# A DeltaNet mixer on eight cores: float32 projections, keys one head ahead, 64-column inverse

## The chip, the cores and the metric

The kernel runs on the 8 cores of one Trainium2 chip as one program with other data on each core. The time is that of the slowest core, in microseconds of the device.

## What is computed

A trunk of two layers over 512 tokens of width 1024, in float32. Layer 0 mixes tokens with a gated DeltaNet of 8 heads, layer 1 with windowed attention; each is followed by a squared-ReLU MLP and a gated per-layer embedding. The part that the change touches is the DeltaNet, cut here to its core:

```python
proj = h @ w_in
qkv = silu(causal_depthwise_conv(proj[..., :3072], conv_w))   # 4 taps
q = l2norm(q) * DN_DK ** -0.5;  k = l2norm(k)                 # per head, 128 wide
beta = sigmoid(b_logit); g = -exp(a_log) * softplus(a_logit + dt_bias)
g = cumsum(g) within chunks of 64
a_mat = strict_lower(k_beta @ k.T * decay) + eye
u, w = triangular_solve(a_mat, [v * beta, k_beta * exp(g)])
for each chunk n:
    v_new = u_n - w_n @ state
    o = q_n @ state + a_n @ v_new
    state = state * exp(g_last) + k_n.T @ v_new
return (rmsnorm(o, norm_w) * silu(z)) @ w_out
```

## The kernel before, in words

Every core runs the recurrence of all 8 heads over the tokens that it needs and keeps 128 of them for what follows. The weights of both layers stream from memory as 104 pieces of 1 MB (`load_piece`, queue of SP) through a ring of 15 slots, of which 6 (`wRaw`) are there during the mixer; after the mixer its buffers become the other 9.

The mixer takes the 512 tokens as 4 tiles of 128. `first_norm_*`, `scale_act` and `first_tr_*` normalize and transpose them; the transposed tokens are kept as a high part `aH`, a rest `aL`, and a plain float32 copy `aX` of the last 132 tokens. `gates_*` work out decays. Then `dn_pe`, `dn_act`, `dn_dve` and `dn_pool` issue, each on its engine, first the projections of head 0 and then 10 steps, i = 0 to 9. Step i holds four stages of a software pipeline: head p = i+1 is projected, head a = i gets its decays and Gram matrices, head c = i-1 has its triangular inverse grown, head b = i-2 runs the recurrence (`walk`, `solve`, `update`). The order on every engine is that of the text of `dn_step_pe`, `dn_step_act`, `dn_step_dve` and `dn_step_pool`; semaphores alone tie the engines together, and an instruction that waits holds all behind it on its engine.

A head has four projections (queries, keys, values, gate z), each of 8 units (one unit is one block of 128 rows of the weights). Keys and values span 512 tokens. Their units are three one-pass products in the rounded type, `product` (lines 203 to 205), of split weights `wH`, `wL` and `aH`, `aL`; the splits are made by `prep_hi` (ScalarE), `prep_lo` (VectorE) and `prep_pool` (GpSimd). Queries and z span 132 and 128 tokens and are float32 (`plain`, line 199). `fill(n)` issues the next n units of head p between the small products of the recurrence.

After a projection ScalarE makes four scaled copies (`taps_act`, line 696), GpSimd adds them (`taps_pool`, line 707), ScalarE takes a tanh, VectorE finishes the SiLU (line 729). The 64-token triangular blocks are inverted from 16-wide blocks: these are inverted on VectorE (`blocks_inverse`), pass through memory, and are doubled at three levels by `lower`, `masked`, `corner`, `grown`, `inv_tr` and `inverse`, on 128-wide tiles. `tail` and `os_pool` norm the output of head b, `out_tr` transposes it at the end of a step.

## Time and profile before

| what | us |
|---|---|
| median of 3 runs (lowest, highest) | 604.49 (602.96, 615.53) |
| the profiled execution | 602.72 |
| its span on the slowest core (core 4) | 601.0 |
| spans of the 8 cores | 592.5 to 601.0 |
| PE busy | 510.2 (85%), 2452 matmul records |
| DVE busy | 256.0 (43%) |
| ACT busy | 162.9 (27%) |
| POOL busy | 155.8 (26%) |

PE is TensorE, DVE VectorE, ACT ScalarE, POOL GpSimd, SP the queue that issues the transfers. The span splits at about 322 us: the mixer is before, the MLPs, embeddings and attention are behind it. A float32 product leaves two records of PE, a one-pass product or a transpose one.

### The profile page before, as it was taken

The page shows a single profiled execution, that of the slowest core. Times are in us where ns is not written, and L with a number is a line of the kernel's source. Part 1 is how long each engine was busy: PE and PEld are TensorE (multiplying, and loading weights), DVE is VectorE, ACT ScalarE, POOL GpSimd, SP SyncE. Part 2 cuts the span into 40 slices and gives each one's busy share as a digit, 9 for nine tenths or more (in the row PEclk, how much of TensorE's full clock was granted, in tenths as well). Part 3 has the DMA queues.
Part 4 walks back from the last instruction along what each step waited for, and adds up shares of the span by engine and source line. Part 5 has one row for each costly group of instructions (what it writes and reads, how often), then busy time and mean ns, then how long its engine had stood idle before and what let it go on. Part 6 is the DMA issues. An engine that isn't in the chain of part 4 may idle for free.

```text
span 601.0 us, 7086 instructions; the slowest of 8 cores (592.5 to 601.0 us)
## 1 busy us (share of the span) xinstructions
PE 510.2 (85%) x2452; PEld 329.5 (55%) x2452; DVE 256.0 (43%) x639; ACT 162.9 (27%) x409; POOL 155.8 (26%) x214
## 2 busy tenths in 40 slices
PE   0398869898989898986967999999998958999972
PEld 0367768787878787865643444444444333444420
DVE  0355666877878787677343000000012352110123
ACT  3576524444444443331002000000022032100022
POOL 2527754655555556450001000000001100000000
PEclk9999979999999999999796999999999968999998
DMA  7930424242324242426897999999998847999981
GB/s 194 313 134 1 160 57 142 61 140 62 139 59 143 58 142 58 143 63 212 268 339 274 268 320 334 301 285 310 290 279 280 271 149 192 344 306 339 330 302 25
DMA packets 58195, 121.48 MB, mean 202 GB/s; under 512 B 17648, under 2 KB 30064, under 8 KB 58160
## 3 DMA queue, kind: packets, MB, share of 16 engines
q1 hardware_dynamic: 58160, 121.03, 64.0%
q8 instruction: 20, 0.33, 0.2%
q14 instruction: 15, 0.12, 0.1%
HBM read 117.60 MB, written 3.41 MB: 201 GB/s over the span
## 4 chain that ended last, share of the span: by engine, by line
issue 50%; PE 23%; DVE 15%; DVEq 4%; POOL 2%; ACT 2%; POOLq 1%; DMA 1%; ACTq 0%; SPq 0%
PE psum L199 3%; PE psum L870 3%; PE psum L203 3%; PE psum L205 3%; PE psum L204 3%; DVEq L1106 2%; DVE terms L1104 2%; DVE wL L181 2%; PE psum L884 2%; PE psum L822 1%; DVE half L1107 1%; DVE blk L1107 1%; PE psum L389 1%; PE psum L798 1%; DVE xScaled L1074 1%
## 5 line engine op out<-in xcount | busy, mean ns | idle before, releaser
L199 PE MATMUL psum<-wRawMore,X 128*64 128x512 f32 (+1 forms) x256 | 90.3, 611 | 0.6 <-ACT X L1337 0.3
L1372 POOL TENSOR_TENSOR rs<-ms,small 128x1 f32<-128x1 f32 (+1 forms) x6 | 3.2, 541 | 263.9 <-DVE ms L1365 263.9
L199 PEld LDWEIGHTS psum<-wRawMore,X 128*64 128x64 f32 (+1 forms) x256 | 33.9, 165 | 45.6 <-issue 43.8
L203 PE MATMUL psum<-aH,wH 128*128 128x512 f32 x128 | 55.2, 431 | 0.0
L707 POOL TENSOR_TENSOR tapsQV<-tapsQV 128x128 f32<-128x128 f32 (+3 forms) x48 | 44.5, 941 | 36.2 <-ACT tapsQV L696 33.9
L199 PE MATMUL psum<-wRawMore,Y 128*128 128x512 f32 (+1 forms) x144 | 48.5, 595 | 2.5 <-DMA wRawMore<-in_panels 2.5
L205 PE MATMUL psum<-aL,wH 128*128 128x512 f32 x128 | 50.4, 394 | 0.0
L204 PE MATMUL psum<-aH,wL 128*128 128x512 f32 x128 | 50.0, 391 | 0.0
L707 POOL TENSOR_TENSOR tapsK<-tapsK 128x511 f32<-128x511 f32 (+2 forms) x24 | 35.3, 1486 | 38.0 <-ACT tapsK L696 36.9
L1508 DVE TENSOR_SCALAR hid<-psum 128x512 f32<-128x512 f32 x8 | 5.5, 691 | 92.3 <-PE psum L199 92.3
L199 PE MATMUL psum<-wRaw,X 128*128 128x512 f32 (+1 forms) x112 | 42.0, 595 | 0.0
L199 PE MATMUL psum<-wRaw,Y 128*128 128x512 f32 (+1 forms) x112 | 37.8, 595 | 0.3 <-DMA wRaw<-in_panels 0.3
L696 ACT ACTIVATE tapsQV<-psum,convCols 128x128 f32<-128x128 f32 (+2 forms) x64 | 28.3, 528 | 31.1 <-DVE work L729 31.1
L199 PEld LDWEIGHTS psum<-wRawMore,Y 128*128 128x128 f32 (+1 forms) x144 | 19.8, 163 | 29.7 <-issue 25.9
L199 PE MATMUL psum<-aX,wRaw 128*128 128x132 f32 (+1 forms) x256 | 34.8, 281 | 0.0
L199 PEld LDWEIGHTS psum<-aX,wRaw 128*128 128x128 f32 x256 | 33.0, 196 | 0.9
L1518 ACT ACTIVATE Y<-psum 128x512 f32<-128x512 f32 x8 | 4.8, 597 | 97.3 <-PE psum L1462 97.3
L389 PE MATMUL psum<-ident,xScaled 128*128 128x128 f32 x32 | 6.2, 375 | 24.7 <-ACT xScaled L363 24.7
L205 PEld LDWEIGHTS psum<-aL,wH 128*128 128x128 f32 x128 | 24.0, 188 | 5.4
L181 DVE TENSOR_TENSOR wL<-wRaw,wH 128x384 fp32r<-128x384 f32 (+1 forms) x28 | 25.1, 896 | 3.9 <-ACT wH L171 3.6
L199 PEld LDWEIGHTS psum<-wRaw,X 128*128 128x128 f32 (+1 forms) x112 | 15.8, 164 | 19.8 <-issue 19.4
L199 PEld LDWEIGHTS psum<-wRaw,Y 128*128 128x128 f32 (+1 forms) x112 | 15.4, 164 | 20.1 <-issue 18.7
(265 smaller groups left out, 890.8 us busy)
## 6 DMA issues: line engine op xcount, KB each, us to landing
wRaw<-in_panels SPq DMA_DIRECT2D x104, 512.0 KB, 6.9
wRawMore<-in_panels SPq DMA_DIRECT2D x104, 512.0 KB, 9.1
work<-in_x SPq DMA_DIRECT2D x4, 512.0 KB, 7.6
low_blocks<-work SPq DMA_DIRECT2D x8, 256.0 KB, 2.3
xScaled<-inv_blocks SPq DMA_DIRECT2D x8, 256.0 KB, 3.1
inv<-inv_blocks SPq DMA_DIRECT2D x8, 256.0 KB, 2.9
inv_blocks<-terms SPq DMA_DIRECT2D x2, 258.0 KB, 11.6
h<-in_x_own SPq DMA_DIRECT2D x1, 512.0 KB, 19.5
```

The costliest lines, as they stand in the source:

```text
L181: last = nc.vector.tensor_tensor(wL[:, n % NS, a:b], raw(n)[:, c + a:c + b], wH[:, n % NS, a:b].bitcast(F32), ALU.subtract)
L199: return nc.tensor.matmul(o, x, w, start=first, stop=last)
L203: nc.tensor.matmul(o, wh, xh, start=first, stop=False)
L204: nc.tensor.matmul(o, wl, xh, start=False, stop=False)
L205: return nc.tensor.matmul(o, wh, xl, start=False, stop=last)
L389: last = nc.tensor.transpose(bank[b][:, rng(t)], xScaled[:, t, rng(k)], ident[:])
L696: last = nc.scalar.activation(o, i, ACT.Copy, scale=convW[:, CONV - 1 - c, bass.ds(b * HEADS_A + h, 1)])
L707: return g.tensor_tensor(taps[:, o, c], taps[:, o, c], taps[:, i, c], ALU.add)
L870: per_tile(lambda t: nc.tensor.matmul(bank[BY][:, rng(t)], lowT[c % 2][:, t, :], inv[c % 2][:, t, :], start=True, stop=True)).then_inc(t_d ...
L884: per_tile(lambda t: nc.tensor.matmul(bank[BX][:, rng(t)], invT[c % 2][:, t, :], tMask[:, t, :], start=True, stop=True)).then_inc(p_done, 1)
L1104: tt(tm[:, q], left[:, q].unsqueeze(1).to_broadcast([NB, m, m, m]), right[:, q].unsqueeze(2).to_broadcast([NB, m, m, m]), ALU.mult)
L1106: dve.drain()
```

## The change

**Projections.** Keys and values are now float32 products like the others (`plain`, one unit is one product of 512 columns); the splits, `wH`, `wL`, `aH`, `aL`, `prep_hi`, `prep_lo` and `prep_pool` are gone, `aX` holds all 512 tokens. The order of blocks is a list, `ORDER`: K0, K1, V0, Q0, Z0, K2, V1, Q1, Z1, and so on. So step i projects K of head i+1 and V, Q, Z of head i; before, it was all four of head i+1. What follows V, Q and Z (SiLU, transposes, query Gram) moves to the stage of head c, one step later. A block may start when the block two before it in `ORDER` has left its bank (`left`).

**Ring.** 11 slots in the mixer and 4 after it.

**Inverse.** 64 columns wide: products of 64 by 64 on the two diagonal blocks of a tile, in the two halves of the partitions; a matrix transpose by float32 product; the top level copies the corner in.

**Start.** The first norm runs on DVE before the rotary angles; ACT and DVE each scale two tiles and each gain four; the gate logits are float32 products with the tokens as the stationary operand.

**Order within a step.** `fill` is spread otherwise, and the Pool order is new: convolution of K (head p), `gA`, convolution of V (head a), the power for the output norm (`os_pool`, head b), convolution of Q. The two kernels' ops per step are otherwise the same.

```diff
+def projections():
+    order = [(K_, 0)]
+    for h in range(HEADS_A):
+        if h + 1 < HEADS_A:
+            order.append((K_, h + 1))
+        order += [(V_, h), (Q_, h), (Z_, h)]
+    return order
+ORDER = projections()
+PLACE = {b: s for s, b in enumerate(ORDER)}
...
-RAW_DN = 6
-RAW_MORE = 9
+RAW_DN = 11
+RAW_MORE = 4
 RAW = RAW_DN + RAW_MORE
-RING = [2, 3, 6, 7, 8, 9, 10, 11, 12, 13, 14, 4, 5, 0, 1]
+AX_SLOT, TAPS_K_SLOT, TAPS_V_SLOT = RAW_DN, RAW_DN + 2, RAW_DN + 3
+RING = [9, 10, 0, TAPS_K_SLOT, 1, 2, 3, 4, AX_SLOT, AX_SLOT + 1, TAPS_V_SLOT, 5, 6, 7, 8]
...
         def first_norm_dve(dve):
             dve.wait_ge(x_ss, NT)
             nc.vector.tensor_scalar(msq[:, 0:NT], ssq[:], 1.0 / D, EPS, ALU.mult, ALU.add).then_inc(x_ms, 1)
+            dve.wait_ge(x_r, 1)
+            for t in (1, 3):
+                nc.vector.tensor_scalar(xScaled[:, t, :], xTok[t], rCol[:, t:t + 1], None, ALU.mult).then_inc(x_scaled_dve, 1)
...
+            pe.wait_ge(const_in, N_CONST)
             for k in range(KT):
-                pe.wait_ge(x_lo, k + 1)
-                last = product(bank[4][0:GATE_COLS, :], gwH[:, k, :], gwL[:, k, :], aH[:, k, :], aL[:, k, :], k == 0, k == KT - 1)
-            last.then_inc(gateT_done, 1)
-        def gates_pe2(pe):
-            pe.wait_ge(gateT_ok, 1)
+                ax_ready(pe, k)
             for t in range(NT):
-                last = nc.tensor.transpose(logits[:, t, :], kHatT[0:GATE_COLS, rng(t)], ident[0:GATE_COLS, 0:GATE_COLS])
+                for k in range(KT):
+                    last = nc.tensor.matmul(logits[:, t, :], aX[:, k, rng(t)], gw[:, k, :], start=k == 0, stop=k == KT - 1)
...
+        STEP_LOADS = [RAW_DN] + [2 * i + 9 for i in range(1, HEADS_A)] + [26]
...
+        def left(pe, s):
+            kind, h = ORDER[s]
+            if kind == K_:
+                pe.wait_ge(taps_k, h + 1)
+            elif kind == V_:
+                pe.wait_ge(taps_v, h + 1)
+            elif kind == Q_:
+                pe.wait_ge(taps_q, h + 1)
+            else:
+                pe.wait_ge(zf_ok, h + 1)
+        def project_pe(pe, u0, u1):
...
+                s, k = u // KT, u % KT
+                if k == 0:
+                    landed(pe, s // 2)
+                    if s >= 2:
+                        left(pe, s - 2)
+                tok = TOKENS[ORDER[s][0]]
+                c = (s % 2) * D + k * P
+                last = plain(bank[s % 2][:, 0:S - tok.start], raw(s // 2)[:, c:c + P], aX[:, k, tok], k == 0, k == KT - 1)
...
+                if l < NG:
+                    per_block(lambda t, r: nc.tensor.matmul(compact[BY][r, t], lowT[c % 2][r, t, r], inv[c % 2][r, t],
+                                                            start=True, stop=True)).then_inc(t_done, 1)
+                else:
+                    r0, r1 = blockOf
+                    per_tile(lambda t: nc.tensor.matmul(compact[BY][r1, t], lowT[c % 2][r0, t, r1], inv[c % 2][r0, t],
+                                                        start=True, stop=True)).then_inc(t_done, 1)
...
             decay()
+            solve(0)
             if a is not None:
-                pe.wait_ge(ss_ok, 2 * a + 2)
-            solve(0)
-            grams()
-            if p is not None:
-                fill(8)
+                pe.wait_ge(ssk_ok, a + 1)
+            keys_gram()
+            if a is not None:
+                fill(2)
             update(0)
-            fill(1)
+            if a is not None:
+                fill(2)
             walk(1)
+            if b is None:
+                fill(10)
+            if a is not None:
+                fill(1)
             lower(0)
-            fill(1)
             solve(1)
             fill(2)
+            corner(0)
             update(1)
-            corner(0)
+            fill(1)
             walk(2)
+            inv_tr(0)
             fill(1)
+            lower(1)
             solve(2)
-            fill(5)
-            lower(1)
+            fill(2)
+            corner(1)
             update(2)
-            inv_tr(0)
-            ready[0] = out_limits[1]
-            fill(1)
+            fill(2)
             walk(3)
-            corner(1)
-            fill(1)
-            solve(3)
+            inv_tr(1)
             fill(1)
             lower(2)
-            inv_tr(1)
-            update(3)
+            solve(3)
             fill(2)
             corner(2)
+            update(3)
+            fill(4)
+            keys_tr()
             values_tr()
-            fill(2)
             queries_tr()
-            fill(3)
-            keys_tr()
-            fill(UNITS)
-            fill(2)
+            fill(4)
+            queries_gram()
+            fill(4)
             out_tr()
-            return done[0]
-        def dn_step_act(act, b, c, a, p, pieces):
+            fill(None)
...
+            if b is None:
+                if p is not None:
+                    taps_k_act(act, p)
+                inverse(0)
+            else:
+                inverse(0)
+                if p is not None:
+                    taps_k_act(act, p)
+            inverse(1)
+            q_part()
+            if p is not None:
+                tanh_k_act(act, p)
             if a is not None:
-                tanh_act(act, a, 2)
-            if p is not None:
-                taps_act(act, p, 0)
-                tanh_act(act, p, 0)
-            inverse(0)
-            if p is not None:
-                taps_act(act, p, 1)
-            q_part()
-            prep_hi(act, pieces[1])
-            inverse(1)
-            if p is not None:
-                tanh_act(act, p, 1)
-                squares_act(act, p, 0)
+                taps_v_act(act, a)
             squares_of_out()
             if p is not None:
-                taps_act(act, p, 2)
-                squares_act(act, p, 1)
-        def dn_step_dve(dve, b, c, a, p, pieces):
+                squares_k_act(act, p)
+            if c is not None:
+                squares_q_act(act, c)
+            if a is not None:
+                taps_q_act(act, a)
...
             grown(0)
-            prep_lo(dve, pieces[0], 0)
+            if c is not None:
+                silu_v_dve(dve, c)
+            masked(1)
             solved(2)
-            if p is not None:
-                g_next_dve(dve, p)
-                silu_dve(dve, p, 0)
             pairs_inverse()
             blocks_inverse(2)
             advance(2)
-            masked(1)
+            grown(1)
+            residual(3)
             blocks_inverse(4)
-            residual(3)
-            grown(1)
+            masked(2)
             solved(3)
-            prep_lo(dve, pieces[0], 1)
-            masked(2)
+            if p is not None:
+                silu_k_dve(dve, p)
             blocks_inverse(8)
+            grown(2)
             advance(3)
             blocks_out()
-            if p is not None:
-                silu_dve(dve, p, 1)
             tail(0)
-            prep_lo(dve, pieces[1], 0)
+            if c is not None:
+                dve.wait_ge(vtr_done, c + 1)
+                dve.wait_ge(vs_ok, c + 1)
+                tt(vSc[:, c % 2], t4(bank[BZ]), bc(kScale[:, c % 2, :]), ALU.mult).then_inc(vs_tok, 1)
             tail(1)
-            grown(2)
-            if a is not None:
-                dve.wait_ge(vtr_done, a + 1)
-                dve.wait_ge(vs_ok, a + 1)
-                tt(vSc[:, a % 2], t4(bank[BZ]), bc(kc[:, 1, :]), ALU.mult).then_inc(vs_tok, 1)
+            if c is not None:
+                dve.wait_ge(decM_ok, c + 1)
+                dve.wait_ge(kq_done, c + 1)
+                tt(attT[c % 3], bank[BX][:, 0:P], decM[c % 2], ALU.mult).then_inc(att_ok, 1)
             tail(2)
...
+                g.tensor_tensor(rq, nrmQ[:, 1:2], minusHalf[:, 0:1], ALU.pow).then_inc(rq_ok, 1)
             if p is not None:
-                taps_pool(pool, p, 0)
-            prep_pool(pool, pieces[0])
-            if p is not None:
-                taps_pool(pool, p, 1)
+                conv_k_pool(pool, p)
                 gA_pool(pool, p)
+            if a is not None:
+                conv_v_pool(pool, a)
             if b is not None:
                 os_pool(pool, b)
-            prep_pool(pool, pieces[1])
+            if a is not None:
+                conv_q_pool(pool, a)
...
+            project_pe(pe, 0, 2)
+            gates_pe(pe)
+            project_pe(pe, 2, 2 * KT)
             gates_pe3(pe)
-            project_pe(pe, 0, 25, UNITS, first=True)
-            feat_tr(pe, 0, 0)
-            pe.wait_ge(gate_e, 3)
-            feat_tr(pe, 0, 1)
-            out = 0
+            project_pe(pe, 2 * KT, 2 * KT + 4)
+            pe.wait_ge(neg_ok, 1)
+            keys_tr_pe(pe, 0)
+            project_pe(pe, 2 * KT + 4, AHEAD * KT)
+            done = [AHEAD * KT, 0]
```

## Rows read from the trace of the kernel before

**Rows 1.** Windows per step: us, busy (records) of PE, PEld, DVE, ACT, POOL, clock, DMA, GB/s.

```profile
55.30:82.40 27.10, 19.22 (x109) 16.89 (x108) 19.43 (x41) 13.21 (x40) 20.15 (x19) 0.90 0.29 94
82.40:109.70 27.30, 25.07 (x165) 22.55 (x164) 17.13 (x39) 12.09 (x29) 13.81 (x14) 0.97 0.36 108
109.70:139.10 29.40, 27.44 (x191) 24.54 (x190) 23.18 (x58) 12.90 (x35) 16.73 (x18) 1.00 0.37 106
...
259.00:285.20 26.20, 19.58 (x120) 14.73 (x119) 19.87 (x54) 4.63 (x17) 7.71 (x8) 1.00 0.50 155
285.20:306.30 21.10, 17.63 (x89) 13.07 (x89) 9.31 (x26) 1.90 (x5) 0.56 (x1) 0.84 0.91 283
306.30:321.90 15.60, 8.79 (x30) 5.33 (x30) 5.58 (x21) 0.77 (x3) 0.54 (x1) 0.71 0.99 360
321.90:451.00 129.10, 129.00 (x331) 59.39 (x332) 11.45 (x25) 10.56 (x26) 1.83 (x6) 0.98 0.95 291
```

**Rows 2.** Waits of PE in steps 2 to 6: total us, times, longest.

```profile
PE psum L736 <- DVE oTok L1035: 4.3, 5, 0.9
PE psum L911 <- DVE oTok L1054: 4.2, 5, 1.0
PE psum L822 <- DVE vNew L1020: 2.3, 4, 0.6
```

**Rows 3.** Timeline of PE in step 4: start, length, instruction, idle before it.

```profile
169.33 1.06 PE L831 MATMUL psum<-maskIncl,work 128*128 128x128 f32 x8
...
171.58 1.97 PE L199 MATMUL psum<-aX,wRaw 128*128 128x132 f32 x16
...
183.65 0.39 PE L203 MATMUL psum<-aH,wH 128*128 128x512 f32 x1
...
184.33 1.06 PE L870 MATMUL psum<-inv,work 128*128 128x128 f32 x8
```

**Rows 4.** Timeline of PE in the first MLP.

```profile
326.94 7.03 PE L199 MATMUL psum<-wRaw,X 128*128 128x512 f32 x16
```

**Rows 5.** PE groups by form in the mixer: busy us, mean ns.

```profile
L831 PE MATMUL psum<-maskIncl,work 128*128 128x128 f32 x64 | 9.2, 292 | 0.0
```

**Rows 6.** Timeline of PEld in the second MLP, at a change of tile form.

```profile
514.02 0.97 PEld L1458 LDWEIGHTS psum<-pairSum,hid 128*128 128x128 f32 x8 [0.81 <-issue]
```

**Rows 7.** Timeline of PE in the attention: 64-row products.

```profile
484.00 0.72 PE L1642 MATMUL psum<-kTr,qTr 64*128 64x128 f32 x8 [0.55 <-ACT qTr L1677]
```

**Rows 8.** Timeline of ACT in step 4.

```profile
186.57 2.42 ACT L696 ACTIVATE tapsK<-psum,convCols 128x512 f32<-128x512 f32 x4
```

**Rows 9.** Timeline of POOL in step 4.

```profile
189.07 4.75 POOL L707 TENSOR_TENSOR tapsK<-tapsK 128x511 f32<-128x511 f32 x3 [5.48 <-ACT tapsK L696]
...
197.48 0.56 POOL L1199 TENSOR_TENSOR os<-os,small 128x1 f32<-128x1 f32 x1 [1.96 <-DVE os L1048]
```

**Rows 10.** The convolution of the keys: one add on POOL, ns minimum, median, maximum.

```profile
L707 POOL TENSOR_TENSOR tapsK<-tapsK x24: 1256/1298/1998, 48.1 to 252.2; 128x511 f32<-128x511 f32 x8, 128x509 f32<-128x509 f32 x8, 128x510 f32<-128x510 f32 x8
```

**Rows 11.** Timeline of DVE in step 4.

```profile
191.31 1.41 DVE L1104 TENSOR_TENSOR terms<-lowBlk,blk 32x512 f32<-32x512 f32 x1
...
195.55 0.29 DVE L1035 TENSOR_TENSOR oTok<-oTok,psum 128x128 f32<-128x128 f32 x1
...
198.12 0.68 DVE L1051 SCALAR_TENSOR_TENSOR os<-os,rq 128x1 f32<-128x1 f32 x1
198.87 0.29 DVE L1054 TENSOR_SCALAR oTok<-oTok,os 128x128 f32<-128x128 f32 x1
```

**Rows 12.** Timeline of ACT, DVE and PE at the start.

```profile
12.55 0.19 ACT L358 ACTIVATION_READ_ACCUMULATOR xScaled<-work 128x1 f32 x1
...
20.12 0.16 DVE L367 TENSOR_SCALAR small<-ssq 128x4 f32<-128x4 f32 x1
...
24.75 6.15 PE L389 MATMUL psum<-ident,xScaled 128*128 128x128 f32 x32 [24.75 <-ACT xScaled L363]
```

**Rows 13.** Window right behind the gap of PE in step 0.

```profile
80.00:84.00 4.00, 4.00 (x20) 4.00 (x20) 2.46 (x8) 1.14 (x8) 1.28 (x1) 0.50 0.60 146
```

More of the change, by code:

```diff
@@ L349, in consts_pool @@
                 keep(v, b - 1, [[0, n], [-1, 2 * b]], 0)
+            for r in blockOf:
+                g.tensor_copy(maskLev[r], maskFull[r, :, r])
+                pool.drain()
         ssq = sbd("ssq", [P, NT])
@@ L399, in first_tr_dve @@
         def first_tr_dve(dve):
-            for k in range(KT):
-                dve.wait_ge(x_hi, k + 1)
-                nc.vector.scalar_tensor_tensor(out=aL[:, k, :], in0=bank[XB[k % 4]], scalar=gains[:, 0, k:k + 1],
-                                               in1=aH[:, k, :].bitcast(F32), op0=ALU.mult, op1=ALU.subtract).then_inc(x_lo, 1)
+            dve.wait_ge(const_in, N_CONST)
+            for k in range(1, KT, 2):
+                dve.wait_ge(x_tr, max(k + 1, 4))
+                nc.vector.tensor_scalar(aX[:, k, :], bank[XB[k % 4]], gains[:, 0, k:k + 1], None, ALU.mult).then_inc(x_dve, 1)
@@ new lines, in silu_k_dve, with silu_v_dve @@
+        def silu_k_dve(dve, h):
+            dve.wait_ge(tanh_k, h + 1)
+            if h >= 3:
+                dve.wait_ge(ws_done, 3 * (h - 2))
+            nc.vector.scalar_tensor_tensor(out=kF[h % 3], in0=tanhK[:], scalar=1.0, in1=tapsK[:, 0, :],
+                                           op0=ALU.add, op1=ALU.mult).then_inc(kf_ok, 1)
+        def silu_v_dve(dve, h):
+            dve.wait_ge(tanh_v, h + 1)
+            if h:
+                dve.wait_ge(vtr_done, h)
+            nc.vector.scalar_tensor_tensor(out=vF, in0=tanhV, scalar=1.0, in1=tapsV[:, 0, :],
+                                           op0=ALU.add, op1=ALU.mult).then_inc(vf_ok, 1)
@@ new lines, in silu_q_dve, with gate_z_dve @@
+        def silu_q_dve(dve, h):
+            dve.wait_ge(tanh_q, h + 1)
+            nc.vector.scalar_tensor_tensor(out=qF[h % 4], in0=tanhQ, scalar=1.0, in1=tapsQ[:, 0, :],
+                                           op0=ALU.add, op1=ALU.mult).then_inc(qf_ok, 1)
+        def gate_z_dve(dve, h):
+            dve.wait_ge(tanh_z, h + 1)
+            nc.vector.scalar_tensor_tensor(out=zF[h % 3], in0=tanhZ, scalar=1.0, in1=bank[PLACE[Z_, h] % 2][:, 0:P],
+                                           op0=ALU.add, op1=ALU.mult).then_inc(zf_ok, 1)
@@ L1029, in advance @@
                     else:
[L1030 removed]
+                        stt(out=state[:], in0=state[:], scalar=gate[:, b, EL_, n:n + 1], in1=bank[BS][:, 0:P],
                             op0=ALU.mult, op1=ALU.add).then_inc(s_ok, 1)
@@ new lines, in dn_pe, with fill @@
+            pe.wait_ge(neg_ok, 1)
+            keys_tr_pe(pe, 0)
+            project_pe(pe, 2 * KT + 4, AHEAD * KT)
+            done = [AHEAD * KT, 0]
+            for i, (b, c, a, p) in enumerate(steps()):
+                def fill(n):
+                    if a is not None:
+                        end = blocks_end(i) * KT
+                        u = end if n is None else min(end, done[0] + n)
+                        project_pe(pe, done[0], u)
+                        done[0] = u
+                    else:
+                        u = OUT_END[i] if n is None else min(OUT_END[i], done[1] + n)
+                        out_early_pe(pe, done[1], u)
+                        done[1] = u
+                dn_step_pe(pe, i, b, c, a, p, fill)
```

645 lines of the change are left out of this document (313 added, 332 removed).

## Prediction, made before the changed kernel was run

> **What bounds the kernel now.** I read the windows first, cut where each step begins [rows 1]. The reader is to see three regimes. Steps 0 and 1 take 27.1 and 27.3 us with PE partly idle. Steps 2 to 6 (the first is shown; all five take 149.3 us, from 109.7 to 259.0) take 29.9 us on average and hold some 27.7 us of PE work: PE is the bound there, with VectorE second at 23.2 us in the step shown. Steps 7 to 9 (26.2, 21.1 and 15.6 us) have no projections left, and PE waits for the chain of the recurrence. Then the waits of PE [rows 2]: in steps 2 to 6 it waits 10.8 us in all, 2.2 per step, nearly all for VectorE. Behind the mixer PE is busy 129.0 of 129.1 us [rows 1] in the first MLP, so a mixer that ends x us later ends the kernel x us later: I count no gain or loss there.
>
> **What a unit costs.** A float32 product leaves two records: 8 steps with 4 tiles give 64 records on the decay line [rows 5]. Sixteen records of 512 columns take 7.03 us [rows 4]; less the last one's overlap that is 0.43 a record, 0.86 a product. The split unit before is three records in 184.33 - 183.65 = 0.68 us [rows 3]. So a unit of keys or values gets dearer by 0.18 on PE although one product replaces three: +2.8 us for the 16 of a step. What goes away is off PE: wH on ScalarE, wL on VectorE and Pool, some 4 us of VectorE per step, hidden then behind PE. Queries and z stay as they are: 16 records in 1.97 us, 0.23 a unit [rows 3].
>
> **The inverse, 64 wide.** Before, a group of four tiles is 8 records; 1.06 us with the tail of the last, 0.89 to the next [rows 3]. Now a full group is 16 records of 64 columns on two diagonal blocks; there are six of them a step and two half ones. No row shows the form. The nearest has 64 rows: 8 records in 0.72 us, of which the last's tail is some 0.27, so 0.06 each [rows 7]; that makes 1.0 a group. From below, two blocks that run beside each other at half the cost of that: 0.5. I take 0.85, about that of a group before, so the inverse is worth nothing to PE: 6 x 0.85 + 2 x 0.5 = 6.1. On VectorE the narrower masks and adds save perhaps 1.7 us per step, which lie beside PE.
>
> At a change of tile form the weight load starts after 0.81 us of idle where within a run of this shape it would be half that, and the first product is about 0.1 us late [rows 6]; eight changes in and out per step would be 1 to 2 us. The Trainium skill, "TensorEngine Tiling (Array Packing)", Key Properties, says that changing the tiling mode drains the TensorE; the trace agrees in kind, and by it each of these groups pays an entry and an exit. The sum here goes by the row.
>
> **The start.** Squares are done at 12.74, but the first norm waits until 20.12 behind the rotary code in VectorE's queue, and the transposes start at 24.75 [rows 12]. With the norm first: mean at 12.9, the power about 1.0, two scalings on each of two engines, 1.1 us each, first four transposed tiles at 17.3, eight gains shared by two engines until 20.9. Then two units (1.7), the gate product (64 records whose pitch I bound by the 0.11 of 128-column weights [rows 3]: 7.0), 14 units (12.0), sums (0.6), 8 more units and the key transposes (7.4): step 0 begins at 48.9 instead of 55.3, with K0, K1 and V0 done.
>
> Step 0 has no wide units; its chain is decay 0.9, four copies of K1 2.4 [rows 8], the convolution 4.75 [rows 9], tanh and SiLU 1.3, with VectorE's small inverse ahead of the SiLU, about 4 more, and transposes: 14.7 us. Step 1 begins at 63.6, works off 16 wide units, then waits some 3 us before Z1 for the copies of V1, and ends at 94.4. A PE gap of 6 us in step 0 is likely, since Z0 waits for the copies of V0; before, a gap there left the clock at 0.50 [rows 13], worth some 2 us on what follows. Step 2 then begins at 96.0 instead of 109.7: **-13.7 us**, though V2, Q2 and Z2 (9 us of work) are still to do.
>
> **Steps 2 to 6.** PE alone: 27.7 + 2.8 + 0 = 30.5 us, already 0.6 more than the 29.9 before. But the order sets more. Until the last unit of V, PE has: decay and key Gram 1.8, 16 wide units 13.8, eleven single products 2.5, inverse groups 6 x 0.85 + 0.5 = 5.6, and about 0.6 for `grown(0)`, which is behind `residual(2)` on VectorE: 24.3 us. Behind it stands a chain that isn't on PE: the copies 2.4 + 0.1 [rows 8], then on Pool the convolution of V, 3 adds: 4.75 in the step shown [rows 9], 3 x 1.3 = 3.9 by the median add [rows 10]; I take 3.9, for VectorE has less to do. `os_pool` stands behind this convolution in Pool's queue, and only it lets the output norm go on: from the start of the power at 197.48 to the end of the last scaling at 199.16 [rows 9, 11], 1.75 with the step to PE. `out_tr` waits for that, and behind `out_tr` 4 narrow units, 1.1. Sum 24.3 + 2.5 + 3.9 + 1.75 + 1.1 = **33.5 us**. PE has in the meantime only corner(2), an update, 9 transposes, the Gram and 12 narrow units, 4.7 us, so it stands about 3 us at `out_tr`. VectorE's own chain runs nearly as late: its 8-wide block inverse takes 195.55 - 191.31 = 4.2 us [rows 11], then `grown(2)`, `advance(3)` and the tail. 5 x 33.5 - 149.3 = **+18.2**.
>
> **Steps 7 to 9.** Step 7 now has V7, Q7, Z7 and the same chain of copies, convolution and power; the small inverse gates it as before; I take 28.7, +2.5. Step 8 has 12 output units (10.3 us) where 4 stood, and the values and queries of head 7: 24.6, **+3.5**. Step 9 has the same chain: 0.
>
> **Sum.** -13.7 + 18.2 + 2.5 + 3.5 = +10.5. The profiled execution took 602.72, so 613.2; the median of the runs shown is 604.49, 1.8 above it, and I forecast **613**.
>
> **Loads** are hidden: 11 slots hold everything that steps 0 to 5 need early, and the 11 pieces that were ahead at the end of the mixer can be ahead again. If the blank inverse blocks, queued behind 5 more MB, land late, only step 0 pays, 1 to 2 us. The bottom: nothing.
>
> **Rivals.** (1) The start's gain stays: Pool's convolution is over before the tail needs it, or the 64-wide groups free so much that steps 2 to 6 go down to 29.5 or less. For it: VectorE loses some 6 us of work a step. Against: PE's own 30.5. It gives 602.7 - 13.7 - 1.8 + 1 = 588; it decides below 30 us a step with steps 7 and 8 as before. 0.15.
> (2) The diagonal blocks run side by side: a group is 0.5, six of them save 2.1 us, steps of 31.4: 613 - 10.5 = 603. The Trainium skill, same page, Key Properties, has it that different tiles can execute in parallel; the 64-row products at 0.06 a record against 0.11 of the full form [rows 3, 7] speak for part of it. 0.2.
> (3) The stall at `out_tr` brings the clock down: after 3 us of idle and a thin run of PE the clock was 0.84 and 0.71 in steps 8 and 9 [rows 1], and half right behind the gap in step 0 [rows 13]. Half the clock for the 4 us of [rows 13] in every second step is 1 us a step, the changes of tile form another: 2 us a step, 623. 0.25.
> (4) The forecast itself, 33 to 34 us a step: 0.4.
>
> **Range.** The unknowns are the group (0.5 to 1.0), the convolution (3.9 to 4.75) and the start (4 us either way). From 594 to 626 it leaves out most of rival 1 and the far end of 3. About 2% is what a measurement of this kernel can tell from no change. Faster by that is rival 1, 0.15; slower is rival 3 and the upper part of 4, 0.35; within it 0.5.
>
> **What would show it.** Right: projection records at a pitch of 0.43; step 0 at about 49 and step 2 at about 96; PE's largest wait on the line of `out_tr`, some 3 us per step, released by VectorE's last scaling, which waits for Pool's power, which starts as the convolution of V ends; steps of 33 to 34 us. Wrong: steps of 30 to 31 with PE full (rivals 1 and 2), groups of 64 well under 0.8 us, a step 2 that begins after 100, or waits at `keys_gram` or `lower(0)` instead.

## The result, and the profile after

The changed kernel takes 640.56 us (median of 4 runs, 635.74 to 641.48), the kernel before beside it 603.73 (602.52 to 615.53): a ratio of 1.060, 95% interval 1.056 to 1.063. The forecast was 613, with a range up to 626, so the range missed it by 14.6 us. In some executions of every kernel here the cores of one die, or of both, run at a lower clock than the others and are some per cent slower, which is why ratios are of executions without this, and why spans of the undisturbed cores stand where no ratio could be formed.

First, windows per step of the profiled core, core 4, whose span is 637.5 us. They answer to [rows 1]; left out are steps 3, 5 and 6, which take 35.8, 35.5 and 36.5 us.

```profile
56.19:71.84 15.65, 8.38 (x54) 8.06 (x52) 7.59 (x17) 5.84 (x10) 11.48 (x10) 0.82 0.08 20
71.84:104.58 32.74, 29.58 (x204) 19.77 (x204) 15.66 (x39) 11.56 (x40) 13.43 (x14) 0.93 0.33 86
104.58:138.94 34.36, 30.46 (x230) 20.08 (x229) 20.90 (x60) 11.85 (x37) 14.75 (x18) 0.98 0.32 87
...
174.70:211.21 36.51, 32.62 (x229) 22.24 (x229) 20.00 (x55) 10.84 (x33) 13.42 (x15) 0.92 0.32 72
...
283.15:312.54 29.39, 24.09 (x210) 17.63 (x209) 17.58 (x48) 7.35 (x21) 9.05 (x11) 0.96 0.41 120
312.54:338.57 26.03, 23.40 (x169) 13.89 (x169) 9.23 (x30) 2.62 (x10) 1.29 (x3) 0.88 0.85 236
338.57:353.50 14.93, 7.63 (x30) 4.38 (x29) 5.58 (x21) 0.77 (x3) 1.10 (x2) 0.86 0.45 171
```

The same core by difference to [rows 1], and the mean of the eight cores of the two profiled executions, against the terms of the prediction:

| stretch | forecast | core 4 | mean of 8 cores |
|---|---|---|---|
| up to step 2 (core 4: 109.7 to 104.6) | -13.7 | -5.1 | -2.1 |
| steps 2 to 6 (149.3 to 178.6) | +18.2 | +29.3 | +25.7 |
| step 7 (26.2 to 29.4) | +2.5 | +3.2 | +3.2 |
| step 8 (21.1 to 26.0) | +3.5 | +4.9 | +5.9 |
| step 9 (15.6 to 14.9) | 0 | -0.7 | +0.3 |
| behind the mixer (279.1 to 284.0) | 0 | +4.9 | +0.8 |
| sum | +10.5 | +36.5 | +33.8 |

The 4.9 us behind the mixer can't be put down to the change: from the last `out_tr` to the end of the span, the eight cores take 277.0 to 282.7 us before (mean 280.0) and 278.6 to 285.0 after (mean 280.8), and core 4 has the largest value.

The waits of PE in steps 2 to 6, which answer to [rows 2]:

```profile
PE psum L957 <- DVE oTok L1112: 15.6, 5, 3.1
PE psum L950 <- DVE inv L1135: 2.3, 3, 0.8
PE psum L950 <- DVE xScaled L1135: 1.5, 2, 0.8
```

One wait stands out: 3.1 us at `out_tr` (now L957) in every step, as forecast. What it does to the clock is in two views. The windows of 1 us around the gap that ends step 3, the clock being the third number from the end:

```profile
171.00:172.00 1.00, 0.00 (x0) 0.00 (x0) 0.21 (x1) 0.10 (x1) 1.00 (x3) 0.98 0.05 12
172.00:173.00 1.00, 0.28 (x2) 0.28 (x3) 0.79 (x3) 0.00 (x0) 0.86 (x3) 0.50 0.48 108
...
177.00:178.00 1.00, 1.00 (x7) 1.00 (x6) 0.92 (x2) 1.00 (x4) 0.61 (x1) 0.50 0.00 0
178.00:179.00 1.00, 1.00 (x5) 0.86 (x5) 0.03 (x1) 0.13 (x1) 1.00 (x3) 0.61 0.00 0
```

And the timeline of PE there:

```profile
172.72 0.48 PE L957 MATMUL psum<-ident,oTok 128*128 128x128 f32 x1 [3.12 <-DVE oTok L1112]
172.99 1.91 PE L173 MATMUL psum<-aX,wRaw 128*128 128x128 f32 x8
174.70 1.92 PE L859 MATMUL psum<-maskIncl,work 128*128 128x128 f32 x8
```

PE stands, the granted clock goes to 0.50 (1.2 GHz of 2.4), and it stays there for some 6.8 us (from 172.0 to 178.8), although PE is busy again for the last 6.1 of them. The decay products take 1.92 us where they took 1.06 [rows 3].

The chain that ends in this wait, one step later (the values' last unit ends at 201.2), on ACT, POOL and DVE:

```profile
201.33 2.42 ACT L696 ACTIVATE tapsV<-psum,convCols 128x512 f32<-128x512 f32 x4 [2.26 <-PE psum L173]
...
203.83 4.04 POOL L723 TENSOR_TENSOR tapsV<-tapsV 128x511 f32<-128x511 f32 x3 [6.22 <-ACT tapsV L696]
207.83 0.54 POOL L1268 TENSOR_TENSOR os<-os,small 128x1 f32<-128x1 f32 x1
...
205.25 1.22 DVE L1101 TENSOR_TENSOR os<-nrmQ 128x1 f32<-128x1 f32 x1
...
206.78 0.15 DVE L1107 TENSOR_SCALAR os<-os 128x1 f32<-128x1 f32 x1
...
208.41 0.40 DVE L1110 SCALAR_TENSOR_TENSOR os<-os,nrmQ 128x1 f32<-128x1 f32 x1 [0.82 <-POOL os L1268]
208.88 0.40 DVE L1112 TENSOR_SCALAR oTok<-oTok,os 128x128 f32<-128x128 f32 x1
```

The sum is ready on VectorE at 206.9, the power waits for the convolution until 207.83, and `out_tr` starts at 209.34: 8.1 us behind the values, where the prediction had 2.5 + 3.9 + 1.75 = 8.15.

The start of the same core: the gate product, the 14 wide units behind it, and the first row of step 0; then the windows of 26 to 28 and 34 to 36 us.

```profile
22.43 11.16 PE L456 MATMUL psum<-gw,aX 128*128 128x16 f32 x64
33.43 14.94 PE L173 MATMUL psum<-aX,wRaw 128*128 128x512 f32 x28
...
56.19 1.05 PE L859 MATMUL psum<-maskIncl,work 128*128 128x128 f32 x8
```

```profile
26.00:28.00 2.00, 2.00 (x11) 2.00 (x11) 0.00 (x0) 0.00 (x0) 0.00 (x0) 0.50 1.00 236
...
34.00:36.00 2.00, 2.00 (x3) 0.67 (x2) 0.00 (x0) 1.90 (x5) 0.00 (x0) 0.50 0.94 197
```

The gate product brings the clock to 0.50 with no gap in PE's row. It takes 11.2 us instead of 7.0, the wide units 14.9 instead of 12.0: step 0 begins 7.3 us later than forecast.

### The profile page after: what moved, and what is told of

It reads as the page before. It is cut to its first block, busy times and chain, and to the rows that moved or that the text cites. A ratio compares the mean times of both kernels' runs of the same rounds, so it can differ in the third digit from the quotient of the medians.

```text
span 637.5 us, 7768 instructions; the slowest of 8 cores (623.0 to 637.5 us)
## 1 busy us (share of the span) xinstructions
PE 549.3 (86%) x2808; PEld 310.0 (49%) x2808; DVE 219.6 (34%) x601; ACT 139.6 (22%) x386; POOL 125.6 (20%) x198
## 4 chain that ended last, share of the span: by engine, by line
issue 57%; PE 26%; POOL 7%; DVE 4%; POOLq 4%; ACT 1%; DVEq 0%; ACTq 0%
PE psum L173 14%; POOLq L726 3%; POOL tapsK L723 2%; POOL tapsV L723 2%; PE psum L859 2%; PE psum L456 2%; PE psum L867 1%; PE psum L839 1%; POOL work L800 1%; PE psum L824 1%; PE psum L848 1%; ACT tapsV L696 1%; PE psum L911 1%; PE psum L366 1%; POOLq L1441 1%
## 5 line engine op out<-in xcount | busy, mean ns | idle before, releaser
L173 PE MATMUL psum<-aX,wRaw 128*128 128x512 f32 (+2 forms) x512 | 166.6, 463 | 10.6 <-ACT tapsV L696 8.4
L173 PEld LDWEIGHTS psum<-aX,wRaw 128*128 128x128 f32 x512 | 83.4, 210 | 46.8 <-issue 45.3
L173 PE MATMUL psum<-wRaw,X 128*128 128x512 f32 (+1 forms) x256 | 92.1, 605 | 0.8 <-DMA wRaw<-in_panels 0.6
L173 PE MATMUL psum<-wRaw,Y 128*128 128x512 f32 (+1 forms) x192 | 65.0, 595 | 3.6 <-DMA wRaw<-in_panels 3.6
L173 PEld LDWEIGHTS psum<-wRaw,X 128*128 128x128 f32 (+1 forms) x256 | 34.6, 165 | 44.5 <-issue 41.3
L723 POOL TENSOR_TENSOR tapsV<-tapsV 128x511 f32<-128x511 f32 (+2 forms) x24 | 33.2, 1397 | 58.6 <-ACT tapsV L696 57.5
L173 PE MATMUL psum<-wRawMore,X 128*64 128x512 f32 (+1 forms) x112 | 41.1, 610 | 0.1
L173 PE MATMUL psum<-wRawMore,Y 128*128 128x512 f32 (+1 forms) x64 | 23.3, 647 | 2.2 <-DMA wRawMore<-in_panels 2.2
L957 PE MATMUL psum<-ident,oTok 128*128 128x128 f32 x8 | 3.4, 425 | 22.0 <-DVE oTok L1112 22.0
L696 ACT ACTIVATE tapsV<-psum,convCols 128x512 f32<-128x512 f32 (+3 forms) x32 | 19.3, 684 | 11.3 <-PE psum L173 11.3
L696 ACT ACTIVATE tapsK<-psum,convCols 128x512 f32<-128x512 f32 (+3 forms) x32 | 19.4, 693 | 10.7 <-PE psum L173 10.7
L173 PE MATMUL psum<-wRaw,mixed 128*128 128x512 f32 x32 | 18.2, 687 | 0.6 <-DVE mixed L1117 0.6
```

The costliest lines, as they stand in the source:

```text
L173: return nc.tensor.matmul(o, x, w, start=first, stop=last)
L696: last = nc.scalar.activation(tapsOf[kind][:, c, c:S], src[:, 0:S - c], ACT.Copy, scale=w)
L723: return g.tensor_tensor(buf[:, o, c], buf[:, o, c], buf[:, i, c], ALU.add)
```

## The experiments

**Keep PE busy at `out_tr`.** Four dummy products of 384 columns ahead of it in steps 2 to 6, nothing else:

```diff
             queries_gram()
             fill(4)
+            if b is not None and p is not None:
+                for _ in range(4):
+                    nc.tensor.matmul(bank[BS][:, P:S], ident[:], aX[:, 0, P:S], start=True, stop=True)
             out_tr()
```

> The changed kernel, with four idle float32 products of 384 columns (0.64 us each, 2.6 us together, into unused columns of a bank) on TensorE ahead of out_tr in steps 2 to 6. They fill most of the 3.1 us for which it stands there, and change nothing else. My theory (the gap at out_tr takes the clock down to 0.50 for the 5 to 6 us behind it): the clock stays at 1.00, the last four z units, the decay and key Gram products behind the gap run at full speed, 2.9 us less in each of five steps, 14 us in all: 626 us. Rival (TensorE's own work sets the steps, and the fall of the clock costs nothing because other engines are late too): the added work is added time, 640 to 653 us.

Measured: 630.92 to 633.77 us, median 631.82, ratio to before 1.047 (1.044 to 1.050). One of its steps:

```profile
174.66:208.40 33.74, 32.43 (x238) 20.83 (x237) 19.99 (x56) 10.82 (x33) 13.42 (x15) 1.00 0.30 82
```

All of steps 2 to 6 take 33.7 to 33.8 us at clock 1.00 on this core, where they took 34.4 to 36.5, and 33.7 to 34.1 on all eight. The work added costs nothing, since it lies in the gap; the clock's fall was worth 2.0 us a step on core 4. By the ratios the whole kernel gained some 8 us, little more than half of what was expected. The expectation went by core 4, whose five steps took 178.6 us; the mean of the eight cores goes from 175.2 to 168.9, so there the fall was worth 1.3 us a step.

**GpSimd's power ahead of the convolution of V.**

```diff
-            if a is not None:
-                conv_v_pool(pool, a)
             if b is not None:
                 os_pool(pool, b)
+            if a is not None:
+                conv_v_pool(pool, a)
```

> The changed kernel with one exchange in the Pool queue: the power for the output norm (os_pool) ahead of the convolution of the values. In the profile VectorE has its operand ready 0.9 us before the convolution ends. My theory that two chains end nearly together at out_tr: the gap shrinks by 0.9 us a step and no more, since VectorE's chain is then last; the clock still falls; about 5 us less, 635 us, and the later convolution of the values costs nothing in the next step. Rival (Pool's queue alone makes the gap): the gap is gone, 20 us or more.

Measured: 635.04 and 636.8 us, ratio 1.053 (1.050 to 1.056): the 5 us expected, and not the rival's 20. But PE's wait at `out_tr` only goes from 3.1 to 2.7, by 0.4 and not by 0.9. VectorE's last two scalings show why:

```profile
172.41 1.21 DVE L1110 SCALAR_TENSOR_TENSOR os<-os,nrmQ 128x1 f32<-128x1 f32 x1
173.70 1.20 DVE L1112 TENSOR_SCALAR oTok<-oTok,os 128x128 f32<-128x128 f32 x1
```

They took 0.40 each; now the convolution runs beside them. The power no longer waits for the adds, but VectorE's own small instructions do.

**The same, and VectorE's sum earlier.** The edit above, and in `dn_step_dve` the 8-wide block inverse in two halves (0 and 1):

```diff
+            blocks_inverse(8, 0)
             if p is not None:
                 silu_k_dve(dve, p)
-            blocks_inverse(8)
-            grown(2)
             advance(3)
-            blocks_out()
+            blocks_inverse(8, 1)
+            grown(2)
             tail(0)
+            blocks_out()
```

> As the run before, and on VectorE the end of the recurrence goes ahead: advance(3) between the two halves of the widest block inverse, tail(0) ahead of blocks_out. My theory: both chains are shortened by some 2.4 us, the gap at out_tr falls under 1 us, and with it the clock stays up: 2.4 + 2.9 us in each of six steps, about 30 us less, 609 us. Rival (the added cost is TensorE's work on the float32 units): 635 to 640 us.

Measured: 634.56 us at the lowest, by a single execution, so no ratio. The trace decides:

```profile
PE psum L957 <- DVE oTok L1112: 11.5, 5, 2.3
```

A miss: expected was a gap under 1 us, it went to 2.3. The scalings took 1.13 and 1.20 us again. Nor did the clock stay up. On the profiled core the steps are 33.1 to 34.0 us with clocks of 0.97 to 1.00, but on core 3 of the same execution step 3 takes 35.96 us at clock 0.93. Steps 3 to 6, which each follow such a gap, had a clock below 1.00 in 29 of 32 cases in the changed kernel (eight cores, gap 3.1, mean clock 0.95), in 16 of 16 on the undisturbed cores with the power first (gap 2.7, 0.97), in 22 of 24 on those here (gap 2.3, 0.97), and in none of 32 with the dummies (gap 0.55). So a gap of 2.3 us brings the clock down nearly as often as one of 3.1, though less far on the mean.

**Units of keys and values cheaper.** Three one-pass products instead of one float32 product, with a scaled identity for the weights:

```diff
+                if ORDER[s][0] in (K_, V_):
+                    plain(o, wR[:], aR[:, k, tok], k == 0, False)
+                    plain(o, wR[:], aR[:, k, tok], False, False)
+                    last = plain(o, wR[:], aR[:, k, tok], False, k == KT - 1)
```

> The changed kernel with the key and value units as three one-pass products again, 0.68 instead of 0.86 us; their stationary operand is a constant and not the weights, so the projections of keys and values are left out and only their time is kept. My theory: the last unit of V comes 16 x 0.18 = 2.8 us earlier in steps 1 to 6 and 1.4 in step 7, and the chain behind it moves with it; with 24 units at the start that is about 22 us: 618 us. The gap at out_tr stays at 3 us. Rival (VectorE's or Pool's chain sets the steps by itself): the gap grows by what the units give, and only the start gains, 636 us.

Measured: 628.43 to 630.34 us, ratio 1.042 (1.040 to 1.045). Step 2 begins at 99.0 on the mean of the eight cores instead of 104.8, and steps 2 to 6 take 168.1 us instead of 175.2, 1.4 less a step where 2.8 were expected. So only about half of the 22 us came. In step 2 of core 7, the one step at clock 1.00, the time is 31.9 where the changed kernel has 33.7 to 33.8 at that clock: 1.8 us less. PE's busy time there is 2.3 us less (27.6 against 29.9), and a wait of 0.7 us for VectorE (`xScaled`) has come in. The gap at `out_tr` stays at 2.8 to 3.1 us, as expected, so the chain moves with the last unit of V. The rest is lost at the clock, whose mean in steps 3 to 6 is 0.93 instead of 0.95; why it falls more is open.

**Gate products between wide units.**

```diff
-            gates_pe(pe)
-            project_pe(pe, 2, 2 * KT)
+            for t in range(NT):
+                gates_pe(pe, t)
+                project_pe(pe, 2 + 2 * t, 4 + 2 * t)
+            project_pe(pe, 10, 2 * KT)
```

> The changed kernel, with the 64 narrow products of the gate logits no longer in one run: 16 of them, then two wide units, four times. Theory: the long run of 16-column products is what brought the clock to 0.50 from 26 to 39 us, so in this order the clock stays at 1.00, step 0 begins near 51 instead of 55 to 56, and the kernel takes 640.6 - 5 = 635.5. Rival: the clock falls at that place for another reason (the thin stretch of transposes ahead of it), then step 0 begins at 55 again and the time is 640.

Measured: 640.70 us by a single execution, no gain where 5 us were expected. On its profiled core (6) the clock is 1.00 where the narrow products were, against 0.52 on that core in the changed kernel; the same holds on all eight cores. Yet step 0 begins at 55.2 instead of 55.1. The window from 30 to 32 us and the waits of PE from 20 to 56 us:

```profile
30.00:32.00 2.00, 2.00 (x9) 1.04 (x8) 0.00 (x0) 0.00 (x0) 0.00 (x0) 1.00 0.94 358
```

```profile
PE psum L787 <- DVE gate L1327: 2.0, 1, 2.0
PE psum L466 <- DVE gt L448: 0.8, 1, 0.8
```

The theory on the clock held, since the transposes ahead, which the rival blamed, are still there. Its price didn't hold: the logits are complete later, and PE waits 2.8 us for what ScalarE and VectorE make of them.

**The output norm clear of V's chain.** On ScalarE (first cut) the squares go ahead of V's copies, on VectorE (second) the sum ahead of the second half of the block inverse. On GpSimd (third) the power goes first, and the convolution of V waits until VectorE has made the last scaling:

```diff
                 tanh_k_act(act, p)
+            squares_of_out()
             if a is not None:
                 taps_v_act(act, a)
-            squares_of_out()
...
+            blocks_inverse(8, 0)
             if p is not None:
                 silu_k_dve(dve, p)
-            blocks_inverse(8)
+            advance(3)
+            tail(0)
+            blocks_inverse(8, 1)
             grown(2)
-            advance(3)
             blocks_out()
-            tail(0)
...
-            if a is not None:
-                conv_v_pool(pool, a)
             if b is not None:
                 os_pool(pool, b)
+            if a is not None:
+                if b is not None:
+                    pool.wait_ge(on_ok, b + 1)
+                conv_v_pool(pool, a)
```

> The changed kernel with the output norm taken out of the way of V's chain on each engine: ScalarE squares before the copies of V, VectorE works out the sum ahead of the second half of its 8-wide block inverse, GpSimd takes the power first and starts the convolution of V only when VectorE has made the last scaling. Theory: the steps are long because of the order at out_tr and the clock's fall behind it, not because of the work. PE's wait there goes from 3.1 to under 1 us, no step has a fall of the clock, steps 2 to 6 take 31.4 instead of 35.7 on the mean, step 7 gains 3: 640.6 - 24 = 616. Rival: float32 projections of keys and values make the step long by themselves, and what is freed at out_tr turns up as waits inside the step: steps of 33 and more, 631.

Measured on core 0: two of the five windows, the waits in them, and VectorE's scalings:

```profile
170.81:202.37 31.56, 29.96 (x231) 19.55 (x229) 20.33 (x56) 10.94 (x33) 13.91 (x16) 1.00 0.33 88
202.37:233.94 31.57, 29.96 (x231) 19.56 (x230) 19.98 (x56) 10.94 (x33) 13.92 (x16) 1.00 0.31 88
```

```profile
PE psum L874 <- DVE xScaled L1138: 4.5, 5, 1.2
```

```profile
200.75 0.14 DVE L1110 SCALAR_TENSOR_TENSOR os<-os,nrmQ 128x1 f32<-128x1 f32 x1
200.97 0.29 DVE L1112 TENSOR_SCALAR oTok<-oTok,os 128x128 f32<-128x128 f32 x1
```

On cores 0 to 5 the steps take 31.6 to 31.9 us at clock 1.00, with no wait at `out_tr` and scalings of 0.14 and 0.29. These steps came as forecast. The whole can't be given as a ratio, as no execution was free of disturbed cores (651.91 to 677.1 us). Its undisturbed cores span 613 to 623 us (mean 618), those of the changed kernel 623 to 640 (mean 631). That is some 13 us, not 24. The five steps give 17 of them (158.1 instead of 175.2 on the mean). Step 7 gives none of the 3 us expected: from one `out_tr` to the next it takes 30.9 us, as before the edit (30.8). Step 2 begins at 107.8 on the mean, 3.0 us later than in the changed kernel.

The kernel before has undisturbed cores of 598 us on the mean, so with `out_tr` clear the changed one is still 20 us slower. Steps 2 to 6 are 9 of them. Steps 7 to 9 are 10 more (71.2 us on cores 0 to 5 against 60.8), and no run takes these apart.

The edit acts on three engines at once, so what each part gives is not shown.

**Both edits.**

> Both edits of the two runs before in one kernel: gate products spread between wide units, and the output norm clear of V's chain. Theory: they are worth the same together as apart, 616 - 5 = 611, still 1% above the kernel before since PE alone needs some 30.1 us a step where it had 29.9 to the whole of it. Rival: the steps absorb the start, and the time is that of the second edit alone.

Measured: the same 31.5 to 31.9 us a step. Step 2 begins at 105.5 on the mean (103.4 to 108.8), and the undisturbed cores span 612 to 622 (mean 617), within 1 us of the edit alone; again no execution was free of disturbed cores (651.9 to 661.45). The rival was right: the order of the gate products is worth next to nothing.

**The kernel before, first norm ahead of the rotary code.** Only this part of the change:

```diff
-            rope_dve(dve)
             first_norm_dve(dve)
             gates_dve(dve)
             first_tr_dve(dve)
+            rope_dve(dve)
```

> The kernel before with one thing of the change: VectorE runs the first norm, the gates and the scaling of the first transposes ahead of the rotary code. Theory: the start was gained by this order alone and everything behind step 0 moves up with it, so the transposes begin near 15 instead of 24.75, step 0 at 47 to 49 instead of 55.3, and the kernel takes 604.5 - 7 = 597. Rival: the six slots of weights and their loading, or the splits on VectorE and GpSimd, hold the projections at the start, step 0 begins no earlier than 53, and the time stays at 602 or more.

> The kernel before with VectorE's first norm ahead of the rotary code, alone, for a cleaner comparison with the kernel of two edits beside it. Step 0 began at 47.0 to 48.5 on three cores of its first profile where it had been 49.9 to 55.3. Theory: the slowest core gains what the latest start gains, 604.5 - 5 = 599.5. Rival: the slowest core is another one, that began early anyway: 602.

Measured: step 0 begins at 47.0 to 48.5 on the eight cores, where the kernel before had 49.9 to 55.7. On cores 4, 2 and 5 the gain is 6.7, 2.7 and 2.9, the larger where the start was late. Step 2 begins at 101.4 on the mean instead of 106.9, so this order alone gives 5.5 us. Of the time there is one value without disturbance in twelve executions, 600.15, where the lowest of the kernel before beside it is 603.89: about 4 us, by a single execution.

**The kernel before with float32 units.** The inverse, the order and the other engines stay:

```diff
-   last = product(o, wH[...], wL[...], aH[...], aL[...], k == 0, k == KT - 1)
+   last = plain(o, wH[...].bitcast(F32), aH[...].bitcast(F32), k == 0, k == KT - 1)
```

> The kernel before, whose units of keys and values are one float32 product of the rounded weights and tokens (two records) in place of three one-pass products; the two small terms of each sum are left out, the splits are still made. It changes nothing on the other engines and nothing in the order. Theory: a unit costs 0.86 instead of 0.68 as in the prediction, and PE bounds steps 2 to 6, so each of them takes 2.2 to 2.8 us more, 32.1 to 32.7 instead of 29.9; with 4 us for the start and steps 0, 1 and 7 the kernel takes 604.5 + 16 = 620. Rival: the waits inside the step (2.2 us) and the smaller number of weight loads take most of it up, steps of 31 and less, 611.

Measured: 611.31 to 617.71 us, ratio 1.015 (1.004 to 1.026). Steps 4 and 5 on core 4 and a run of three units:

```profile
166.42:198.06 31.64, 30.25 (x174) 21.89 (x173) 23.46 (x61) 12.88 (x35) 16.83 (x18) 1.00 0.31 95
198.06:230.09 32.03, 30.36 (x173) 21.94 (x173) 23.64 (x61) 13.27 (x37) 17.42 (x18) 1.00 0.30 95
```

```profile
178.73 2.74 PE L199 MATMUL psum<-aH,wH 128*128 128x512 f32 x6
```

PE's work grows by 2.6 us a step, nearly the 2.8 of the prediction; the mean step goes from 29.9 to 31.8, so 1.9 of it lengthen the step. That is less than the 2.2 to 2.8 expected, and the time is nearer to the rival's 611 than to 620. The step is about that of the changed kernel once `out_tr` is clear (31.6).

**The kernel before with its output norm earlier.** With the first norm ahead, and:

```diff
-            blocks_inverse(8)
             advance(3)
-            blocks_out()
+            blocks_inverse(8, 0)
+            tail(0)
             if p is not None:
                 silu_dve(dve, p, 1)
-            tail(0)
+            blocks_inverse(8, 1)
+            blocks_out()
+            tail(1)
             prep_lo(dve, pieces[1], 0)
-            tail(1)
```

ScalarE squares ahead of the tanh, GpSimd takes the power ahead of `gA`.

> The kernel before with two edits: VectorE's first norm ahead of the rotary code, and the output norm early in each step (VectorE adds the output and works out the sum ahead of the halves of its 8-wide block inverse, ScalarE squares ahead of the tanh of the keys, GpSimd takes the power ahead of gA). Theory: what helps the changed kernel helps this one too, PE's wait at out_tr goes from 1.0 to about 0 in steps 2 to 6 and from 4.0 to about 1 in step 7, the start gains 3 to 7: 604.5 - 5 - 4 - 3 = 592.5. Rival: the chain of the next step (block inverses through memory, kScale) becomes late in place of the tail, the steps stay at 29.9 and only the start's gain is left, 599.

Measured: ratio 1.013 (1.003 to 1.022), a miss for both theories. PE's waits at the ends of steps 2 to 5 on core 4, and the scalings:

```profile
PE psum L911 <- DVE oTok L1054: 14.1, 4, 3.5
```

```profile
193.57 1.12 DVE L1051 SCALAR_TENSOR_TENSOR os<-os,rq 128x1 f32<-128x1 f32 x1
194.77 1.20 DVE L1054 TENSOR_SCALAR oTok<-oTok,os 128x128 f32<-128x128 f32 x1
```

Meant to close a gap of 1.0, the edit opened one of 3.5: the scalings now stand behind 2.5 us of block inverse and then run beside GpSimd's adds. On cores 0 to 5 the steps went from 29.9 to some 32.7 us, and those behind a gap had clocks of 0.91 to 0.96. With no float32 unit and no new inverse in it, the kernel before shows the same gap and the same fall of the clock.

**The same with the scalings early too.**

```diff
             silu_dve(dve, p, 1)
+            tail(1)
             blocks_inverse(8, 1)
             blocks_out()
-            tail(1)
...
             os_pool(pool, b)
+            pool.wait_ge(on_ok, b + 1)
             gA_pool(pool, p)
```

> The kernel before with the first norm ahead of the rotary code and the output norm early, as in the run of two edits, but with VectorE's last two scalings also ahead of the second half of the 8-wide block inverse, and GpSimd's gA only once they are done. Theory: in that run PE stood 3.5 us at out_tr because the scalings stood behind the block inverse and took 1.1 and 1.2 us beside GpSimd's adds, where they take 0.2 and 0.3 with GpSimd idle; here both causes are gone, PE's wait at out_tr is under 0.5 us, steps 2 to 6 take 29.1 instead of 29.9, step 7 gains 2.5, the start 3 to 7: 604.5 - 5 - 4 - 2.5 = 593. Rival: the block inverse, now last, makes the diagonal blocks or keys of the next step late, the steps stay at 29.9, and only the start's gain is left, 599.

Measured: ratio 0.994 (0.988 to 0.9997), which is under the 2% that a measurement of this kernel can tell from no change. Its two lowest times are 596.5 and 597.5, the kernel before's 601.6 and 602.6; 593 was expected. A step on core 5 and the scalings:

```profile
158.85:188.46 29.61, 27.89 (x189) 24.67 (x189) 23.61 (x60) 13.09 (x35) 17.90 (x18) 1.00 0.35 102
```

```profile
186.09 0.15 DVE L1051 SCALAR_TENSOR_TENSOR os<-os,rq 128x1 f32<-128x1 f32 x1
186.32 0.29 DVE L1054 TENSOR_SCALAR oTok<-oTok,os 128x128 f32<-128x128 f32 x1
```

The wait at `out_tr` is gone in steps 2 to 6 and 1.8 instead of 4.0 in step 7. On cores 0 to 5 the steps from 3 on are 29.6 to 29.7, not 29.1. PE now waits for the recurrence and 0.3 a step for `gA`, not for the block inverse that the rival named. This version has the lowest time of all; how much of it is the first norm isn't settled.

## Why the prediction failed

Of the 26.0 us that the sum (+10.5) lacks on core 4 (+36.5), 11.1 lie in steps 2 to 6, 8.6 at the start, 1.4 in steps 7 to 9 and 4.9 behind the mixer.

**Steps 2 to 6: the clock's fall stood in a rival, not in the sum.** The sum had 33.5 us a step, and steps in which the clock hardly falls take 33.7 to 34.0, in the changed kernel (the first two on cores 2 and 6) and with dummies. The stall, its size, its releaser and the chain behind it were as told. What failed is that the sum puts the clock behind the stall at nothing. Rival 3 gave "1 us a step" for it, from the 4 us of [rows 13] in every second step. It is 6.8 us at 1.2 GHz behind a gap, in nearly every step, and costs up to 2.8: 1.3 a step on the mean of the cores and 2.0 on core 4. On core 4 the 29.3 us split into 8.7 for the work (31.6 - 29.86, times 5), 10.5 for the gap (33.7 - 31.6) and 10.1 for the clock (35.7 - 33.7). So the order of the queues costs 20.6 there, more than twice the work, and some 17 on the mean.

**The unit of keys and values** was sized right on PE: 0.855 a unit and 2.6 us a step against 0.86 and 2.8, of which 1.9 shows.

**The inverse** was sized right too, though not by its records. A group and its neighbours on core 4:

```profile
119.81 1.88 PE L173 MATMUL psum<-aX,wRaw 128*128 128x512 f32 x4
121.62 0.68 PE L932 MATMUL psum<-xScaled,inv 64*64 64x64 f32 x16
122.23 0.49 PE L848 MATMUL psum<-vNew,kDec 128*128 128x128 f32 x2
122.56 1.88 PE L173 MATMUL psum<-aX,wRaw 128*128 128x512 f32 x4
124.28 0.38 PE L824 MATMUL psum<-state,work 128*128 128x128 f32 x2
124.50 0.39 PE L826 MATMUL psum<-state,qk 128*128 128x128 f32 x2
```

From the group's start to the next instruction it is 0.61. But two units ahead of it take 1.81 where they take 1.72 ahead of a full product, and the product behind it takes 0.33 where the same form takes 0.22. With these the group costs 0.81, against 0.85 taken and rival 2's 0.5. The 0.2 stand only at a change of the tile form; the sum counted no change by itself, and for rival 3 the changes were a further 1 us a step, which the 33.7 measured leave no room for. The Trainium skill, "TensorEngine Tiling (Array Packing)", Key Properties, has a change of tiling mode drain TensorE. The trace agrees, at about 0.1 us for the entry and 0.1 for the exit. In a step at clock 1.00 (step 2 of core 0) the last unit of V ends 24.6 us behind the start of the step, where the sum had 24.3.

**The start failed twice.** The term took 109.7 of core 4 as the kernel's. But the cores start apart: step 2 began at 101.0 to 113.9 before (mean 106.9) and at 102.0 to 105.9 after (mean 104.8). On the mean the gain is 2.1, not 13.7; the late cores gain, and the early ones lose up to 4.7. And the gate product was priced at full clock, while on every core the clock fell to 0.50 during it. On core 4 step 0 begins 7.3 us later than forecast, and steps 0 and 1 take 1.3 more. Spreading the gate product out showed that the clock wasn't the only limit: the logits' chain is as late. With 24 wide units at 0.86 ahead of step 0, where the split order had 16 at 0.68 and 16 narrow ones, step 0 on the mean begins at 55.0, later than before (52.4). The first norm ahead, in the kernel before, gave 5.5 us by itself, so what else the change did to the start took more than 3 of them back.

**Steps 7 to 9.** Step 7 missed by 0.7. It has the gap at its end too, 3.0 us, and the clock's fall behind it lies in step 8 (0.88), which missed by 1.4 on core 4 and 2.4 on the mean. Step 9 is 0.7 shorter on core 4 and 0.3 longer on the mean. No run separates these terms.

**Behind the mixer** nearly nothing was lost on the mean (0.8 us).

**The last addition.** The 1.8 us by which the median before lies above the profiled execution was named and not added: with it the sum would have been 615, still far below 640.

What stays open: why the clock falls far behind some gaps of 3.1 us, less behind others, and hardly at all behind a few. A gap of 0.55 us never brought it down, nor did the gaps of up to 1.0 us in the kernel before (clock 1.00 in steps 3 to 6 of all eight cores). At 2.3, 2.7 and 3.1 it fell in nearly every step that followed one, and steps near 36 us occur at each of the three.

## What to carry to other kernels

A stall in front of TensorE costs itself and what the clock loses behind it: here 2.1 us a step, and 2.0 on the worst core or 1.3 on the mean. Put both into the sum, not the second into a rival. Before an operation is moved earlier, look at what GpSimd does at the moment when VectorE's short instructions run: an edit meant to close a gap of 1.0 made one of 3.5. And a term read from one core's start belongs to that core; read all cores before subtracting.

## What the runs showed of the hardware

- A VectorE instruction on 128x1 took 0.14 us with GpSimd idle and 1.12 to 1.22 beside its adds (1.3 us each), a 128x128 scaling 0.29 and 1.20. The Trainium skill, "SBUF — State Buffer", section "SBUF: two separate sides", calls the port pair that the two share an exclusive lock, held for a whole instruction. The rows agree: the delay is about that of one add, whatever the size of VectorE's own instruction.
- The granted clock fell to 0.50 in a run of 32 float32 products of 16 columns, 64 records (from 25 us on core 4), without a gap in PE's row, and stayed at 1.00 when two wide units stood behind every 8 of them. The Trainium skill, "TensorE: Matmul & The Clock Gate", "What's actually happening", has the clock follow how busy PE was recently. PE's row was full in both orders (2.00 of 2.00 us), so the row alone doesn't foretell the clock.
- Dummy products in a gap kept the clock at 1.00 and cost nothing: some 8 us off the kernel.
